# The attention's step before or after a gate's or branch's eviction, in layers of two token tiles

**Profiler page.** How to read it: one execution, slowest core, us unless ns; L and a number is a source line. 1 busy time by engine, 2 the same in 40 slices (tenths; PEclk the granted TensorE clock), 3 DMA queues, 4 the chain that set the end, 5 groups by cost and what they waited for, 6 DMA issues and landing times.

```text
span 2774.2 us, 40432 instructions
## 1 busy us (share of the span) xinstructions
PE 2633.7 (95%) x14708; PEld 2139.0 (77%) x14708; DVE 1669.2 (60%) x2516; ACT 1381.6 (50%) x2241; POOL 103.5 (4%) x112
## 2 busy tenths in 40 slices
PE   8999998998999999899999999999999899999998
PEld 7768887676888888778876777778778578767997
DVE  5654444656898999454555545553454566455776
ACT  5644434654777777433435443432233534445655
POOL 2000001000000000000000100000000110010000
PEclk9999999999999999999999999999999999999999
DMA  7439795444899998322331223454454234334464
GB/s 226 136 120 274 243 305 139 134 131 163 303 321 335 319 318 308 93 76 62 86 90 49 80 68 115 122 170 133 142 162 107 77 107 126 94 107 132 143 186 156
DMA packets 353482, 448.03 MB, mean 161 GB/s; under 512 B 19873, under 2 KB 198177, under 8 KB 353313
## 3 DMA queue, kind: packets, MB, share of 16 engines
q1 hardware_dynamic: 349792, 435.44, 50.1%
q0 software_dynamic: 3232, 9.97, 1.3%
q10 hardware_dynamic: 288, 0.36, 0.0%
HBM read 444.63 MB, written 1.08 MB: 161 GB/s over the span
## 4 chain that ended last, share of the span: by engine, by line
PE 82%; DVE 8%; ACT 6%; issue 4%; DMA 1%; DVEq 0%; ACTq 0%
PE ps L2486 20%; PE ps L2534 17%; PE ps L2473 15%; PE ps L2547 8%; PE ps L2538 4%; PE ps L2555 2%; PE ps L2843 2%; PE ps L2854 2%; ACT w_hi L1082 2%; PE ps L2742 2%; PE ps L2874 2%; PE ps L2840 1%; PE ps L2573 1%; DVE w_lo L1611 1%; PE ps L2427 1%
## 5 line engine op out<-in xcount | busy, mean ns | idle before, releaser
L1611 DVE TENSOR_TENSOR w_lo<-raw,w_hi 128x1024 fp32r<-128x1024 f32 (+1 forms) x578 | 684.8, 1202 | 498.7 <-ACT w_hi L1082 421.1
L1082 ACT ACTIVATE w_hi<-raw 128x1024 fp32r<-128x1024 f32 (+1 forms) x578 | 585.3, 1029 | 274.0 <-PE ps L2486 121.8
L2534 PE MATMUL ps<-w_hi,h_hi 128*128 128x512 f32 (+1 forms) x992 | 403.4, 409 | 12.8 <-DVE h_lo L2099 6.5
L2534 PE MATMUL ps<-w_hi,h_lo 128*128 128x512 f32 (+1 forms) x992 | 379.7, 385 | 0.0
L2473 PE MATMUL ps<-h_hi,w_hi 128*128 128x256 f32 (+1 forms) x1008 | 301.6, 325 | 16.4 <-ACT w_hi L1082 11.3
L2547 PE MATMUL ps<-w_lo,h_hi 128*128 128x512 f32 (+1 forms) x992 | 298.0, 384 | 0.0
L2473 PE MATMUL ps<-h_lo,w_hi 128*128 128x256 f32 (+1 forms) x1008 | 296.8, 320 | 0.0
L2534 PEld LDWEIGHTS ps<-w_hi,h_hi 128*128 128x128 f32 x992 | 187.4, 189 | 71.0 <-issue 31.8
L2473 PEld LDWEIGHTS ps<-h_hi,w_hi 128*128 128x128 f32 x1008 | 192.4, 191 | 49.5 <-ACT w_hi L1082 15.3
L2547 PEld LDWEIGHTS ps<-w_lo,h_hi 128*128 128x128 f32 x992 | 183.2, 188 | 39.0
L2486 PE MATMUL ps<-w_hi,act_hi 128*128 128x512 f32 x520 | 206.2, 397 | 6.5 <-ACT w_hi L1082 6.5
(11 more groups left out here) (316 smaller groups left out, 4190.4 us busy)
## 6 DMA issues: line engine op xcount, KB each, us to landing
raw<-in_w_in SPq DMA_DIRECT2D x196, 512.0 KB, 3.7
arena<-in_w_mod SPq DMA_DIRECT2D x96, 512.0 KB, 5.4
raw<-in_w_up SPq DMA_DIRECT2D x88, 512.0 KB, 4.6
raw<-in_w_gu_exp SPq DMA_DIRECT2D x64, 512.0 KB, 5.5
arena<-in_w_gu_exp SPq DMA_DIRECT2D x64, 512.0 KB, 5.0
arena<-in_w_gu_exp SPq DMA_DIRECT2D x64, 384.0 KB, 3.9
arena<-in_w_dn_exp SPq DMA_DIRECT2D x48, 512.0 KB, 6.3
raw<-in_w_gu_dense SPq DMA_DIRECT2D x44, 512.0 KB, 7.5
```

Source lines behind the costliest of these rows:

```text
L1082: nc.scalar.activation(w_hi[:, half, 0:n], place[:, 0:n], ACT.Copy).then_inc(seg.sig.hi_ready, 1)
L1611: nc.vector.tensor_tensor(w_lo[:, half, 0:n], place[:, 0:n], w_hi[:, half, 0:n].bitcast(F32), ALU.subtract).then_inc(seg.sig.lo_ready, 1)
L2534: ins = mm(ps[:, 2 * h + p % 2, 0:width], x[:, k + c, p * P:(p + 1) * P], wh[:, c * width:(c + 1) * width], start=opens and c == 0 and x i ...
```

**Timings so far.**

| what | value |
|---|---|
| median of 3 runs | 2775.7 us |
| profiled execution, its own time | 2776.01 us |
| its span | 2774.2 us |
| TensorE busy | 2633.7 us (95%) |
| VectorE busy | 1669.2 us (60%) |
| ScalarE busy | 1381.6 us (50%) |
| TensorE's waits at L2854 for L2201, whole run | 15.6 us in 15 places |
| granted TensorE clock, whole span | 0.985 |

**Computes.**

```python
# first layer
y_sb = merge_heads(stick_breaking_attention(...)) @ w_o_sb[l]
y_fx = merge_heads(forgetting_attention(...)) @ w_o_fox[l]
g_sb, g_fx = jnp.split(jax.nn.sigmoid(gate_pre + b_gate[l]), 2, axis=-1)
x = x + (g_sb * y_sb + g_fx * y_fx) @ w_out[l]
# second layer
gates = jax.nn.sigmoid(zg).reshape(B, T, N_BRANCH, D_MODEL)
proj = jnp.einsum('btnc,ncd->btnd', jnp.stack([y_ml, y_ga, y_na], axis=2), w_branch)
o = jnp.sum(gates * proj, axis=2) @ w_out
```

**Patch.** In `finish_unit` of ScalarE and of VectorE, for gate and branch segments with two token tiles, the eviction of a closing part comes behind the steps that ride on it. Segments of four tiles and all others keep their order, as does TensorE.

```diff
             def finish_unit(seg, j):
 
+                stepped = seg.evac in ("gate", "branch") and seg.tiles == TT
                 for p in range(seg.parts(j)):
                     i = seg.ends(j, p)
-                    if i is not None:
+                    if i is not None and not stepped:
                         save_half(seg, j, i)
                     for st, k in seg.beside(j, p):
                         step(st, k)
+                    if i is not None and stepped:
+                        save_half(seg, j, i)
...
```

**Forecast.** TensorE, busy 95% of the span, bounds the kernel; only its waits can be won. Last layer 5.5 us, each first layer 1.5 us and earlier y_lo 1 us make 9.5 us: 2766.5 us, range 2758 to 2775 us.

**After the run.** Run time stayed within half a per cent, down by 0.17%.

The kernel takes 2772.92 us after the change, against 2777.63 us for the kernel before in the same comparison (medians of 19 runs each). The ratio is 0.9983, with a 95% interval of 0.9976 to 0.999: about 4.7 us faster, 2.8 to 6.7 us by the interval. The two profiled executions hide this, as their own times are 2775.75 us after and 2776.01 us before; a single execution of either kernel differs from its median by some microseconds.

What follows compares the result with a forecast made beforehand.

Steps and rivals of the forecast that it cites:

- the transposes that wait for VectorE's scaled weights: At closing units TensorE idles until VectorE has normalised a head's weights: 7.7 us in the last layer, 2.5 us in a first.
- Size in the last layer: Last mixing layer: about 5.5 us gained, as part of the wait comes back one or two items later.
- the slower matmuls: Behind the 3.09 us wait in the last layer matmuls run slower, 1.89 us for the gather; estimated 1.5 us to win.
- The step that failed: First layers: the evicted bank is only wanted a segment later, so evicting late has room; about 1.5 us gained in each.
- the last y_lo: End of an attention: TensorE's waits of 1.4 us and 1.2 us shorten, about 1 us gained.
- The way to the other side: All 22 closing units: late weight splits make TensorE wait for w_hi or w_lo, about 2782 us; slower by over 0.2%: 0.07.

**Why the prediction missed, and what it had right.**

**Main cause.** The change is two changes. Putting a branch's eviction on VectorE behind the attention's step gains 12.4 us: with the branches alone moved the kernel took 2764.03 us against 2776.44. Putting a gate's eviction on ScalarE behind the step costs 6.5 us: with the gates alone moved it took 2782.94 us. The two sum to 5.9 us, within the interval of the measured 4.7 (2.8 to 6.7). The prediction had forecast 9.5 us and set no cost against the gates.

**Where TensorE waits.** The prediction looked for the gain at the transposes that wait for VectorE's scaled weights behind a branch's eviction, and that is where it came from. In the last mixing layer these waits fell from 7.7 to 1.1 us, and the longest stop, 3.09 us, to 0.48.

**Size in the last layer.** It took 5.5 us there, expecting part of the wait to come back an item or two later. Little did: the layer gained 8.5 us by the two traces laid side by side, as the difference between the starts of the same TensorE instructions. After the step VectorE evicts for 2.4 us (1.21 and 1.23) beside TensorE's transposes, gather and scores, which is time in which it had stood idle or waited for scores before. And the slower matmuls behind the long stop are gone: the granted clock was 0.65 in the 4.9 us behind it, which is TensorE mostly at 1.2 of its two levels of 1.2 and 2.4 GHz, and is 1.00 after the change, with the gather at 1.09 us instead of 1.89. That last term, taken as 1.5 us, was about right: the difference falls by 1.6 us over those matmuls. About 1 us of the 8.5 hangs on an instruction of GpSimd that the prediction did not look at: in the three other runs with the branches moved, VectorE's scaling met it and took 1.5 us instead of 0.49, and the stop fell to 1.5 us only. It had a part in the stop of 3.09 us too: VectorE's second addition, beside which GpSimd ran, took 1.73 us there and 1.23 after the change.

**The step that failed: the first layers.** The prediction gave each a gain of 1.5 us; they lost 1.9 and 3.1 us. The step was that the eviction itself has room because its bank is wanted only a segment later. For the branches that holds: with the branches alone moved each first layer gains 1.6 us, some 0.5 of it at the attention's last y_lo. For the gates it fails twice, as two other things wait for a gate's eviction:

- The fox attention's first scores wait for all evictions counted so far, and the last gate is one. Before, most of the 1.28 us load of the tanh's table was hidden in ScalarE's wait for the closing unit; behind the step it is not, and TensorE waits 1.9 and 1.8 us instead of 0.5 in the two first layers. In the second of them the granted clock falls as well (0.62 in the 4.5 us behind the stop, where it was 1.00 before the change), and the difference grows by another 1.5 us. With this one gate evicted first again the waits were 0.5 and 0.6 us, and the kernel took 2768.93 us.
- ScalarE's queue: the next weight rounding stands behind the eviction, and VectorE's subtraction for it stands in front of VectorE's next maximum. At a later gate the timeline after the change shows the eviction (L1231), the rounding (L1082), the subtraction (L1614), the maximum (L2191), the scaling (L2207) and TensorE's transposes (L2860) one behind the other:

```profile
171.92 1.03 ACT L1231 ACTIVATE arena<-ps 128x1024 f32<-128x1024 f32 x1
...
172.83 1.07 ACT L1082 ACTIVATE w_hi<-raw 128x1024 fp32r<-128x1024 f32 x1
...
173.92 1.23 DVE L1614 TENSOR_TENSOR w_lo<-raw,w_hi 128x1024 fp32r<-128x1024 f32 x1 [1.57 <-ACT w_hi L1082]
175.07 0.29 DVE L2191 TENSOR_REDUCE att<-ps 128x1 f32<-128x128 f32 x1
...
175.46 0.29 DVE L2207 TENSOR_SCALAR arena<-arena,att 128x128 f32<-128x128 f32 x1
...
175.80 0.33 PE L2860 MATMUL ps<-ident,arena 128*128 128x128 f32 x1 [1.57 <-DVE arena L2207]
```

Before the change this turn waited 0.66 us. The eviction of 1.03 us had run ahead of ScalarE's copy, in time in which ScalarE waited for TensorE; now it goes through two engines' queues into TensorE's wait. This happens at two gates in each first layer and costs 0.9 us each time.

**The sum.** By the traces the last layer gave about 3 us more than forecast and the two first layers about 9 us less (the 1 us for the last y_lo counted there). That the time of 2772.92 us still lies between 2758 and 2775 us is partly luck, as the surplus covered some of the loss. (The forecast time of 2766.5 us is the profiled execution's 2776.01 us less 9.5; from the median of 2775.7 us it would be 2766.2.)

**The way to the other side.** The prediction named late weight splits as the way to a slower kernel, but as waits for w_hi or w_lo at all 22 units. The splits did come late behind the gates; they showed as waits for scaled weights, at four of the 22, and not as waits for weights.

**The last y_lo.** 1 us was expected of the earlier last step. It came in the first layers, where a branch had stood in front of it: 1.2 to 0.7 us in each. In the last layer a gate stands there, whose eviction had ended together with the gather that y_lo needs (2526.32 and 2526.28 us), and the waits stayed at 1.4 us.

**What to carry to other kernels.**

Before an eviction is put behind other work, look for everything that waits for it: not only the bank's next writer but a counter that a later stage waits for as a whole, and the next instruction in its own engine's queue, followed through the other engines until TensorE. An eviction in front of work that itself waits for TensorE runs in idle time and costs nothing there, as most of the gates' did; one in front of work that TensorE waits for can cost up to its full length, as the branches' did. Try such a move for each engine by itself, since here one half gained 12.4 us and the other took away 6.5.

**What the runs showed of the hardware.**

A stop of TensorE of 3.09 us was followed by 4.9 us at a granted clock of 0.65, and one of 0.48 us at the same place by a clock of 1.00. A stop of 1.8 us was followed by a lower clock in one of the two first layers after the change (0.62 over 4.5 us), and one of 1.9 us at the like place of the other by a clock of 1.00. A stop of 1.57 us at one and the same turn was followed by a clock of 1.00 after the change, and by 0.67 over 5.2 us in the run with one gate evicted first. So such a wait can cost more than its length, and between two alike stretches it may or may not.

VectorE's scaling of 128x512 took 0.49 us when it started 0.19 us ahead of GpSimd's addition, which then took 1.44 us. Where the addition (1.26 us) started first, by up to 0.04 us, the scaling took 1.51 to 1.54 us and ended 0.3 us behind it. So a start that differed by some 0.2 us went with 1 us more of TensorE's wait.

The load of the tanh's table took 1.28 us, and the copy ahead of it ended 0.02 us before it started (128.89 + 0.60 = 129.49, then 129.51). The Trainium skill (ScalarE: Activation LUTs, "What ACT_TABLE_LOAD costs") states about 1283 ns for the load, which this trace agrees with, and about 1380 ns more for a drain, which the trace does not show here: the tanh starts at 130.80 us, 0.01 us after the load's end, so the measured 1.28 us decides.
